# Second layer of a two-layer transformer kernel: the DeltaNet queries of the context tokens are left out

### Which function is being tuned?

```python
def gdn_bidirectional(L, C, ctx_out):            # latent and context features
    ...
    oCf, SCf = gated_delta_chunked(qC, kC, vC, gC[:, :, 0], bC[:, :, 0], S0, ctx_out)
    oLf, _ = gated_delta_chunked(qL, kL, vL, gL[:, :, 0], bL[:, :, 0], SCf, True)
    ...
    o_ctx = oCf + rev(oCb) if ctx_out else None
    return o_lat, o_ctx

def reference(...):
    for layer in range(DEPTH):
        last = layer == DEPTH - 1
        ...
        y, yc = token_mixer(h, hc, ..., not last)
```

### What does the change do?

In layer 2 (`nq` = 4) the following is left out for token tiles 4 and 5: the items ("chan", j, 1) of the query channels j = 0 to 2, and their columns of the convolution, the Silu, the transposes and the copies; the query heads in the squares, sums, powers and products of the norms; the three query transposes and the eviction to `gqT`; and in the preparation the scaled queries, their turns and copies, the products of keys with queries and the gated `IT`. SyncE's waits ahead of the token weights count items by name now. Where a wait for `it_done` also covered the write of `WT`, a wait for `lt_done` is added: in `products` and in `solve` both are waited for, in layer 1 too. In layer 1 nothing else changes, since there `nq` is `NT`.

```diff
-items = [("chan", j, s) for j in range(NGT) for s in range(2)]
+NQT = NGT // 3
+tiles = [nq if j < NQT else NT for j in range(NGT)]
+items = [("chan", j, s) for j in range(NGT) for s in range(2) if s == 0 or tiles[j] == NT]
...
+chan_end = lambda j: number["chan", j, 1 if tiles[j] == NT else 0] + 1
+conv_cols = lambda j: CO if tiles[j] == NT else SEQ
+key_col = lambda i: 0 if i < nq else GH * HD
+key_head = lambda i: 0 if i < nq else GH
...
-        sp.wait_ge(prod, 6 * (c + 1))
+        sp.wait_ge(prod, chan_end(3 * c + 2))
...
-        nc.gpsimd.tensor_tensor(nrm[:, i], nrm[:, i], mh[:, :], ALU.pow).then_inc(rn_done, 1)
+        nc.gpsimd.tensor_tensor(nrm[:, i, key_head(i):], nrm[:, i, key_head(i):], mh[:, key_head(i):], ALU.pow).then_inc(rn_done, 1)
...
-        nc.scalar.activation(cs[:, j % 2], acc[:, j % 2], ACT.Silu).then_inc(silu_done, 1)
+        nc.scalar.activation(cs[:, j % 2, 0:conv_cols(j)], acc[:, j % 2, 0:conv_cols(j)], ACT.Silu).then_inc(silu_done, 1)
...
-        flat = psum[:, b:b + 2, :].rearrange("p b n -> p (b n)")[:, 0:NTOK]
-        nc.scalar.copy(feat[:, :, j * P:(j + 1) * P], flat.rearrange("p (i n) -> p i n", n=P)).then_inc(feat_ready, 1)
+        flat = psum[:, b:b + 2, :].rearrange("p b n -> p (b n)")[:, 0:tiles[j] * P]
+        nc.scalar.copy(feat[:, 0:tiles[j], j * P:(j + 1) * P], flat.rearrange("p (i n) -> p i n", n=P)).then_inc(feat_ready, 1)
...
-        nc.scalar.activation(sqf[:, i % 2], feat[:, i, 0:NQK], ACT.Square).then_inc(fsq_done, 1)
+        nc.scalar.activation(sqf[:, i % 2, key_col(i):], feat[:, i, key_col(i):NQK], ACT.Square).then_inc(fsq_done, 1)
...
-        nc.scalar.copy(gqT[:, :, i * P:(i + 1) * P], flat[:, 0:384].rearrange("p (m n) -> p m n", n=P))
+        if i < nq:
+            nc.scalar.copy(gqT[:, :, i * P:(i + 1) * P], flat[:, 0:384].rearrange("p (m n) -> p m n", n=P))
...
-            evict_chan(j, s)
+            if ("chan", j, s) in number:
+                evict_chan(j, s)
...
-        dve.wait_ge(out_done, 2 * j + 2)
+        dve.wait_ge(out_done, chan_end(j))
...
-        a = acc[:, j % 2]
+        n = conv_cols(j)
+        a = acc[:, j % 2, 0:n]
...
-        ch(nc.vector.tensor_scalar(a, chan[:, j, 0:CO], w(0), None, ALU.mult))
+        ch(nc.vector.tensor_scalar(a, chan[:, j, 0:n], w(0), None, ALU.mult))
...
-            ins = nc.vector.scalar_tensor_tensor(out=a, in0=chan[:, j, k:k + CO], scalar=w(k), in1=a,
+            ins = nc.vector.scalar_tensor_tensor(out=a, in0=chan[:, j, k:k + n], scalar=w(k), in1=a,
...
-        ch(nc.vector.tensor_reduce(nrm[:, i], sqf[:, i % 2].rearrange("p (h d) -> p h d", d=HD), AX.X, ALU.add))
-        nc.vector.tensor_scalar(nrm[:, i], nrm[:, i], EPS, None, ALU.add).then_inc(fss_done, 1)
+        r = nrm[:, i, key_head(i):]
+        ch(nc.vector.tensor_reduce(r, sqf[:, i % 2, key_col(i):].rearrange("p (h d) -> p h d", d=HD), AX.X, ALU.add))
+        nc.vector.tensor_scalar(r, r, EPS, None, ALU.add).then_inc(fss_done, 1)
...
-        ch(nc.vector.tensor_scalar(nrm[:, i, 0:GH], nrm[:, i, 0:GH], HD ** -0.5, None, ALU.mult))
-        v = feat[:, i, 0:NQK].rearrange("p (h d) -> p h d", d=HD)
-        nc.vector.tensor_tensor(v, v, nrm[:, i].unsqueeze(2).to_broadcast([P, 12, HD]), ALU.mult).then_inc(unit_done, 1)
+        if i < nq:
+            ch(nc.vector.tensor_scalar(nrm[:, i, 0:GH], nrm[:, i, 0:GH], HD ** -0.5, None, ALU.mult))
+        v = feat[:, i, key_col(i):NQK].rearrange("p (h d) -> p h d", d=HD)
+        nc.vector.tensor_tensor(v, v, nrm[:, i, key_head(i):].unsqueeze(2).to_broadcast([P, 12 - key_head(i), HD]), ALU.mult).then_inc(unit_done, 1)
...
-        for i in range(NT):
+        for i in range(tiles[j]):
...
-        for m in range(6):
+        for m in range(key_col(i) // P, 6):
...
-        item(("chan", j, 1))
+        if ("chan", j, 1) in number:
+            item(("chan", j, 1))
...
-def phase_gdn_prepare(l, vb, feat, gqT, gkT, U, WT, QT, IT, KO, gS):
+def phase_gdn_prepare(l, nq, vb, feat, gqT, gkT, U, WT, QT, IT, KO, gS):
...
-        for d in range(2):
+        for d in range(2 if H < nq else 0):
...
-        for d in range(2):
+        for d in range(2 if H < nq else 0):
...
-            pool.wait_ge(it_done, n + 1)
+            if H < nq:
+                pool.wait_ge(it_done, n + 1)
+            else:
+                pool.wait_ge(lt_done, n + 1)
...
-            if H:
+            if H and H <= nq:
...
+            elif H:
+                pe.wait_ge(exp_done, 2 * (H - 1) + d + 1)
...
-            pe.wait_ge(it_done, 2 * H)
-        for f, other in ((0, gkT), (1, gqT)):
+            pe.wait_ge(lt_done, 2 * H)
+            pe.wait_ge(it_done, 2 * min(H, nq))
+        for f, other in ((0, gkT), (1, gqT))[0:2 if H < nq else 1]:
...
-        for d in range(2):
+        for d in range(2 if H < nq else 0):
...
-        pe.wait_ge(it_done, 2 * min(G + 3, NT))
+        pe.wait_ge(lt_done, 2 * min(G + 3, NT))
+        pe.wait_ge(it_done, 2 * min(G + 3, nq))
...
-            nc.vector.tensor_tensor(two(IT[:, H, d]), psum[:, 2:4, 192:384], two(KO[:, H, d]), ALU.mult).then_inc(it_done, 1)
+            if H < nq:
+                nc.vector.tensor_tensor(two(IT[:, H, d]), psum[:, 2:4, 192:384], two(KO[:, H, d]), ALU.mult).then_inc(it_done, 1)
...
-phase_gdn_prepare(l, vb, feat, gqT, gkT, U, WT, QT, IT, KO, gS)
+phase_gdn_prepare(l, nq, vb, feat, gqT, gkT, U, WT, QT, IT, KO, gS)
...
```

### What does the profiler show before the change?

The page is one execution under the profiler, slowest core; times in us unless marked ns, Lnnn a source line. Parts: engine busy times, 40 slices in busy tenths (PEclk is TensorE's granted clock), DMA queues, the critical chain, the costliest instruction groups (busy, mean ns, idle before and its releaser), DMA issues. The chain is left out here.

```text
span 3133.5 us, 58196 instructions
## 1 busy us (share of the span) xinstructions
PE 2872.8 (92%) x20886; PEld 1412.8 (45%) x20887; DVE 1488.8 (48%) x2869; ACT 834.4 (27%) x1553; POOL 1121.7 (36%) x1028
## 2 busy tenths in 40 slices
PE   7999898989999999999988999989889989877896
PEld 3654566864543333333323654658745323222232
DVE  2442644854544444444436443628645434333345
ACT  2232552122212222222225232541122212212222
POOL 0020565431045555555521020556221544433440
PEclk8999999999999999999989999999999999998998
DMA  6100540023449999899959100410135699999946
GB/s 248 57 25 8 192 151 7 4 89 136 164 145 353 365 363 360 335 395 397 361 184 374 54 31 35 166 37 4 70 112 221 245 417 412 406 411 410 408 174 247
DMA packets 121597, 671.65 MB, mean 214 GB/s; under 512 B 25336, under 2 KB 47224, under 8 KB 79552
## 3 DMA queue, kind: packets, MB, share of 16 engines
q1 hardware_dynamic: 78560, 569.33, 46.6%
q0 software_dynamic: 38528, 84.02, 7.3%
q10 hardware_dynamic: 4320, 15.73, 1.3%
HBM read 619.64 MB, written 84.93 MB: 225 GB/s over the span
## 5 line engine op out<-in xcount | busy, mean ns | idle before, releaser
L2387 PE MATMUL psum<-arena 128*64 x1792 | 816.7, 610 | 67.1 <-DVE arena L2483 67.1
L2389 PE MATMUL psum<-arena 128*64 128x512 f32 x1792 | 816.8, 610 | 0.0
L2350 POOL DMA_INDIRECT arena<-h,arena x456 | 523.4, 1148 | 405.2 <-DVE arena L1649 281.8
L2387 PEld LDWEIGHTS psum<-arena 128*64 128x64 f32 x1792 | 241.7, 140 | 553.1 <-issue 553.1
L2409 PE MATMUL psum<-arena 128*64 x896 | 408.1, 599 | 12.2 <-DVE arena L2490 12.2
L828 PE MATMUL psum<-arena 128*128 128x480 f32 (+3 forms) x1088 | 401.6, 526 | 7.1 <-ACT arena L654 4.3
L2411 PE MATMUL psum<-arena 128*64 128x512 f32 x896 | 408.1, 599 | 0.0
L828 PEld LDWEIGHTS psum<-arena 128*128 128x128 f32 x1088 | 208.0, 194 | 180.3 <-issue 167.9
L2439 ACT ACTIVATE arena<-psum 128x256 f32<-128x256 f32 x112 | 42.9, 383 | 899.0 <-PE psum L2389 899.0
L2409 PEld LDWEIGHTS psum<-arena 128*64 128x64 f32 x896 | 123.8, 138 | 270.8 <-issue 270.8
L2451 ACT COPY arena<-arena 128x2048 f32 x114 | 216.9, 1903 | 104.5 <-DMA arena<-in_w_gu 93.1
(11 more groups left out here) (363 smaller groups left out, 3943.7 us busy)
## 6 DMA issues: line engine op xcount, KB each, us to landing
arena<-in_w_gu SPq DMA_DIRECT2D x130, 2048.0 KB, 12.2
arena<-in_w_dn SPq DMA_DIRECT2D x130, 1024.0 KB, 16.9
arena<-in_ada SPq DMA_DIRECT2D x24, 2048.0 KB, 8.8
arena<-y_routed SPq DMA_DIRECT2D x40, 1024.0 KB, 15.4
arena<-in_w_gdn SPq DMA_DIRECT2D x6, 1536.0 KB, 12.4
arena<-in_w_out SPq DMA_DIRECT2D x2, 4096.0 KB, 14.2
arena<-in_w_tok SPq DMA_DIRECT2D x4, 1920.0 KB, 7.7
arena<-h,arena POOLq DMA_INDIRECT x464
```

What stands on the lines that cost most here:

```text
L2350: nc.gpsimd.indirect_dma_start(xg[:, u % 2, b], None, h2_quads, bass.IndirectOffsetOnAxis(ap=idx[:, u, b:b + 1], axis=0), bounds_check=QUA ...
L2387: nc.tensor.matmul(psum[half(0), 2 + r, :], xT[:, r, rows_of(k, 0)], W[:, bass.ds(at + k * 2 * DE, 2 * DE)], start=(k == 0), stop=(k == DK ...
L2389: last = nc.tensor.matmul(psum[half(1), 2 + r, :], xT[:, r, rows_of(k, 1)], late_gu[:, k * 2 * DE:(k + 1) * 2 * DE], start=(k == 0), stop= ...
```

### What were the times without the change?

| | |
|---|---|
| median of three runs | 3132.72 us (3129.33 to 3139.34) |
| span of the profiled execution | 3133.5 us |
| own time of the profiled execution beside the span | the page gives none |
| instructions | 58196 |
| TensorE busy | 2872.8 us (92%) |
| VectorE busy | 1488.8 us (48%) |
| ScalarE busy | 834.4 us (27%) |
| GpSimd busy | 1121.7 us (36%) |
| mean granted clock of TensorE | 0.968 |

### What was expected?

TensorE was taken to bound layer 2's front and preparation. Front 12.1 us (10.98 + 0.77 + 0.35) plus preparation 2.1 gave 14.2 off the 3132.7 us median: 3118.5 us, range 3112.0 to 3125.5.

### What happened to the run time?

Faster: a run takes 0.59% less time than it did.

| | before | after |
|---|---|---|
| median | 3137.09 us (9 runs, 3122.2 to 3139.3) | 3115.34 us (9 runs, 3111.8 to 3122.8) |
| ratio, 95% interval | | 0.9941 (0.9928 to 0.9954) |
| span of the profiled execution | 3133.5 us | 3112.3 us |

What follows compares the result with a forecast made beforehand.

Steps and rivals of the forecast that it cites:

- The bound: Layer 2's front and preparation: TensorE, busy 225 of 232 and 158 of 169 us, decides both stages.
- Projection and transposes: Layer 2's front, query tiles 0 to 2: three 256-column halves save 10.29 us and six transposes 0.69, together 10.98.
- Cover of the vector chain: Front, tiles 0 to 2: the chain to the transposes, at most 6.72 us, is covered by TensorE's next half, 6.86.
- Norms: Layer 2's front, token tiles 4 and 5: narrower VectorE reductions shorten TensorE's 2.89 us wait by 0.77.
- Turns: Layer 2's front: 6 of 24 later turns go, and about 0.35 of 0.69 us arrives.
- The slow half: First removed half in layer 2's front, at low clock: priced at 3.43 us, not the 5.25 of the row alone.
- Rival (a): Front: first removed half saves 5.25 us, and the clock stays up at the shortened norms wait; 3116.1 us, chance 0.12.
- The added waits: Ahead of TensorE's products and solves, 22 times over both layers: cost nothing; the other bound was 3.7 us.
- Preparation: Layer 2's preparation, token tiles 4 and 5: VectorE paces, 1.07 us saved a tile (bounds 0.17 and 1.15), 2.1 in all.
- (b): Only the projection's share arrives; preparation updates wait for TensorE and norms gain nothing: 11.7 us, 3121.0 us, chance 0.12.
- (c): Absorbed later: the experts' weight stream sets the end from its own date, nothing left, 3132.7 us; chance 0.04.
- (d): Experts' stage: earlier arrival shifts waits and lowers TensorE's clock; at 0.03 of clock the time is 3145 us; chance 0.02.

Runs made afterwards that it cites:

- e8: The kernel after once more, unchanged, for a second profile and more timed runs; 3117.56 us, ratio 0.9951.
- clean pair: e6 and e7, the kernels after and before with the same spare products in three waits; 3113.60 and 3132.20 us.
- e6: The kernel after with two spare products in each of three TensorE waits in layer 2; 3113.60 us, ratio 0.9929.
- e7: The kernel before with two spare products in each of the same three TensorE waits in layer 2; 3132.20 us, ratio 0.9991.
- e2: The kernel after with the front's part alone, the preparation working on all six tiles as before; ratio 0.9971, 9.1 us less than before.
- e3: The kernel after with only the context half of three query tiles removed; norms, head turns and preparation as before; ratio 0.9968, 10.0 us less.
- e5: The kernel before with only the added waits for the first gated product, 22 over both layers; ratio 1.0002.
- e1: The kernel after with the preparation's part alone, the front treating context queries as before; ratio 0.9992, 2.5 us less than before.

### Why was the prediction right, and where its size was off?

**The range.** That it held is in part luck. The forecast starts from 3132.7 us, the median of three runs; nine gave 3137.09. From there the same terms give 3122.9 and a range from 3116.4 on, which 3115.34 misses. In e8's group, with 3132.99 before and 3117.56 after, base and forecast both fit.

**The bound.** TensorE decides the front, where its removed work came through one for one. In the changed periods of the preparation VectorE's saving came through, as foreseen.

**Projection and transposes, 10.98 us:** 11.01 in the clean pair. **Cover of the vector chain:** no wait at the turns of tiles 0 to 2. **Norms, 0.77:** 0.76. **Turns, 0.35:** 0.33. Together 12.10, and 12.02 between the whole fronts at full clock.

**The slow half.** I priced it at full clock, against 5.25 for the row read alone. In the profile of the kernel after the low clock is still there and costs the next half 1.7 us (8.67 against 6.97 in e6 and e8). So the fall was not the removed half's. The Trainium skill's rule ("TensorE: Matmul & The Clock Gate", Part 1, a budget of time and not a number of matmuls) agrees with this. Rival (a) is out in its first part. Its second part came true in three of four profiles: the clock did not fall at the shortened wait. I had priced that fall at 0.6 us, from the 480-wide group alone, but the turns ahead of it were slow too. From the first turns to the third unit's are 9.49 us before (from 1836.14 to this row) and 8.22 in e7, so it cost 1.27.

```profile
1845.63 1.47 PE L848 MATMUL psum<-arena 128*128 128x128 f32 x12
```

**The added waits, nothing:** periods of 21.35 us in e2 and e3, and 1.0002 in e5.

**Preparation, 1.07 a tile:** this is the term that I mis-sized. The period fell from 21.35 to 20.15 us in clean executions, 1.20 a tile, 2.4 in all, above my upper bound of 1.15. The period is counted from one tile's gate rows to the next. These rows begin and end it in e2 and then in the kernel after:

```profile
2152.91 0.91 PE L1360 MATMUL psum<-arena 128*128 128x384 f32 x2
...
2174.26 0.91 PE L1360 MATMUL psum<-arena 128*128 128x384 f32 x2
```

```profile
2151.84 0.91 PE L1360 MATMUL psum<-arena 128*128 128x384 f32 x2
...
2171.99 0.91 PE L1360 MATMUL psum<-arena 128*128 128x384 f32 x2
```

From VectorE's first mask to its last transpose were 8.44 us before (2174.14 to 2182.58) and 7.24 after. The kernel before:

```profile
2174.14 2.66 DVE L1464 TENSOR_TENSOR arena<-psum,arena 128x384 f32<-128x384 f32 x4 [1.19 <-PE psum L1378]
```

Gated products gave 0.93 of it; the start of them came 0.27 earlier (2.84 us behind the first mask before, 2.57 after) instead of the 0.17 of the idle time. So the wait that vanished gave 0.1 us more than the idle time that the trace shows.

**What the sum left out** is that the clock falls by chance. With the measured terms the removed work is 12.1 + 2.4 = 14.5 us. Between the two first profiles the front differs by 13.00: 12.0 of work, and the fall at the norms (1.27 us), which the kernel after did not have. The preparation differs by 4.19: 2.4 of work, the fall at the last tile (1.5 us), and steady periods of 21.44 to 21.52 before instead of 21.35.

Over the ten unfilled profiles the clock fell at the first channel tile (wait 2.2 us) in 5, at the preparation's last tile (2.1 us) in 4, at the old wait for the norms (2.9 us) in 5 of 5 and at the shortened one (2.1 us) in 1 of 4. The last two would be worth about 1 us on average (three quarters of 1.27), from few profiles.

**What stays open.** The two measurements gave 18.5 and 15.4 us, and the means of all runs on record, 68 before and 14 after, differ by 17.3. The 18.6 us between e6 and e7 speak for a surplus over the removed work; the parts timed alone speak against it, with 2.5 in e1 and 9.1 in e2, 11.6 together. 14.5 us of work and about 1 us of falls lie within both intervals of the kernel after, which neither show a surplus beyond them nor exclude one. The largest scatter that I found lies in attention, which the change does not touch: it lost between 0 and 5.5 us to the clock, while its time at full clock was 136.6 to 137.5 in every profile. The loss was 4.1 us on average in the five profiles with the whole old front and 2.5 in the seven with the whole new one; whether that is chance is not shown.

**Rivals (b), (c), (d).** (b) is out, since the norms and the preparation gave their shares. (c) is out: the shift reached the end. (d) is out: from the scan on the time changed by 1.4 us, at a granted clock of 0.94 before and after. Over all 13 profiles this stretch took 887.5 to 892.5 us.

### What carries over to other kernels?

Where TensorE's groups follow without a gap, price removed work from start to start at full clock, even if the row shows it slow. Where the wait ahead of it stays, the slow time can stay too, for whatever comes next. Where another engine paces, take its saving; a wait that vanishes gave 0.1 us more here than the trace had shown. Take the base of a forecast from more than three runs: here it moved by 4.4 us. Look for falls of the clock before comparing two profiles; a difference of 4 us between two stretches can be one work term of 2.4 and one fall.

### What did the runs show of the hardware?

The same wait of 2.08 us, in the same place, let the granted clock fall in some executions and not in others (4.35 against 2.85 us for the group behind it). At 2.2 us, in one and the same program, it did once and did not once (after, e8). A wait of 2.9 us did in 5 of 5 profiles, one of 4.2 to 4.4 us in 13 of 13. With two spare products in the wait the clock stayed at 1.00 in all eight cases, in three kernels. The strongest of them is the wait for the norms in e7, which unfilled fell each time; behind the unfilled waits of 2.1 to 2.2 us the clock stayed up by itself in 14 of 24 cases. I had not expected that stretches in which the clock falls alike repeat to 0.1 us, as 239.59 and 239.54 or 141.59 and 141.56 do.
